# Two-layer hybrid decoder trunk on one core: C's first two score blocks side by side, its last two products with values side by side, and the later turns of x's second half

## The edit

Two `scores` of C and two `pv` of C are glued to each other, C gets four places for turned probabilities, two of them in the token buffer `tok[:, 0]`, and the turns of x's second half are reckoned to start 2.6 us after their load in place of 1.2.

```diff
-P_RING, PT_RING = {"C": 4, "": 4}, {"A": 4, "M": 2, "B": 8, "C": 2}
+P_RING, PT_RING = {"C": 4, "": 4}, {"A": 4, "M": 2, "B": 8, "C": 4}
...
         behind = {"A": 1, "C": 2}.get(branch)
         if behind and len(unglued[branch]) == behind:
             unglued[branch].pop(0).glue(sc)
+        elif branch == "C" and unglued["C"]:
+            held["opening"].glue(sc)
+        held["opening"] = sc
...
-                turn(("x", jobs_needed), came if jobs_needed else [(x_loads[min(c // 2, 2)], 1.2)], c, m, P, dest, "split", gain, l,
+                turn(("x", jobs_needed), came if jobs_needed else [(x_loads[min(c // 2, 2)], 1.2 if c < half else 2.6)], c, m, P, dest, "split", gain, l,
...
         spread(heads_of(l, "C", C_H), c_items, gates_from + 88.0)
+        unglued["C"][0].glue(unglued["C"][1])
...
-        probT_c = part(PT_RING["C"] * C_BLOCKS // TT).rearrange("p (i c) -> p i c", i=PT_RING["C"])
+        probT_c = part(TT * C_BLOCKS // TT).rearrange("p (i c) -> p i c", i=TT)
...
-                        "C": [probT_c[:, i] for i in range(PT_RING["C"])]}
+                        "C": [probT_c[:, i] for i in range(TT)] + [tok[:, 0, i * NW:(i + 1) * NW] for i in range(PT_RING["C"] - TT)]}
```

## The computation

```python
h = rms_norm(x, g_mix[l])
parts = h @ w_in[l]                     # q, k, v of A and C, latents of B, queries of M, 4 gates
o_a = banded_attention(...)             # A: window 128, 8 heads, 2 key heads, a sink per head
o_b = mla_causal_attention(...)         # B: low-rank queries and keys, 8 heads
for g, (win, dil) in enumerate(((128, 1), (512, 4), (2048, 16))):
    o_g, lse_g = dilated_group(...)     # C: 3 groups of 8 heads, keys at a stride
o_c = (softmax(lse) * o_g).sum(groups)
o_m = memory_attention(...)             # M: 4 heads over 256 memory tokens
y = einsum(o, w_branch); x = x + (sigmoid(gate) * y) @ w_out
x = x + relu(rms_norm(x, g_mlp[l]) @ w_up)**2 @ w_down
```

## Baseline

| | |
|---|---|
| median of 3 runs | 1175.85 us (1175.72 to 1176.62) |
| the profiled execution, its own time | 1176.29 us |
| its span | 1174.5 us |
| TensorE busy | 1169.1 us |
| VectorE, ScalarE, GpSimd busy | 820.3, 697.0, 141.5 us |
| read from HBM | 200.41 MB, 172 GB/s over the span |
| start of C's first scores, of its last product, first layer | 246.23 us, 335.46 us |

### Its profile

The page is one execution under the profiler, slowest core; times in us unless marked ns, Lnnn a source line. Parts: engine busy times, 40 slices in busy tenths (PEclk is TensorE's granted clock), DMA queues, the critical chain, the costliest instruction groups (busy, mean ns, idle before and its releaser), DMA issues.

```text
span 1174.5 us, 18431 instructions
## 1 busy us (share of the span) xinstructions
PE 1169.1 (100%) x6792; PEld 1005.3 (86%) x6792; DVE 820.3 (70%) x1309; ACT 697.0 (59%) x1108; POOL 141.5 (12%) x128
## 2 busy tenths in 40 slices
PE   9999999999999999999999999999999999999998
PEld 8888888888888899998888888888888888999897
DVE  6978888887766764454566788989776766545444
ACT  6767866655544474554565677666655545655453
POOL 6212422300000000000011223222000000000000
PEclk9999999999999999999999999999999999999999
DMA  8754446554576655655656554465555665565653
GB/s 281 224 176 142 139 137 196 162 155 147 166 215 201 183 173 190 187 187 190 199 174 197 145 157 120 140 190 170 162 149 157 188 195 174 185 192 183 194 184 103
DMA packets 127926, 205.80 MB, mean 175 GB/s; under 512 B 9126, under 2 KB 50656, under 8 KB 127712
## 3 DMA queue, kind: packets, MB, share of 16 engines
q1 hardware_dynamic: 122432, 194.64, 54.9%
q10 hardware_dynamic: 4720, 8.92, 2.5%
q0 software_dynamic: 688, 1.08, 0.3%
HBM read 200.41 MB, written 2.10 MB: 172 GB/s over the span
## 4 chain that ended last, share of the span: by engine, by line
PE 96%; DVE 1%; DMA 1%; POOL 0%; ACT 0%; issue 0%; DVEq 0%; POOLq 0%; ACTq 0%
PE ps_d L1589 23%; PE ps_d L1591 23%; PE ps_d L1590 23%; PE ps_b L1580 5%; PE ps_b L1581 5%; PE ps_b L1582 5%; PE ps_b L1647 4%; PE ps_b L1620 3%; PE ps_b L1682 3%; PE ps_b L1655 2%; DMA raw<-in_w_in_dram 1%; DVE w_lo L1285 0%; DMA xs<-in_x_dram 0%; POOL root L1017 0%; ACT w_hi L1081 0%
## 5 line engine op out<-in xcount | busy, mean ns | idle before, releaser
L1285 DVE TENSOR_TENSOR w_lo<-raw,w_hi 128x1024 fp32r<-128x1024 f32 (+5 forms) x376 | 449.5, 1201 | 256.9 <-ACT w_hi L1081 255.9
L1081 ACT ACTIVATE w_hi<-raw 128x1024 fp32r<-128x1024 f32 (+5 forms) x376 | 390.6, 1040 | 383.0 <-PE ps_d L1591 299.2
L1589 PE MATMUL ps_d<-w_hi,h_hi 128*128 128x512 f32 (+3 forms) x704 | 279.9, 398 | 0.2 <-DVE w_lo L1285 0.2
L1591 PE MATMUL ps_d<-w_hi,h_lo 128*128 128x512 f32 (+3 forms) x704 | 267.2, 380 | 0.0
L1590 PE MATMUL ps_d<-w_lo,h_hi 128*128 128x512 f32 (+3 forms) x704 | 266.7, 379 | 0.0
L1589 PE MATMUL ps_d<-w_hi,r_hi 128*128 128x512 f32 (+1 forms) x552 | 217.8, 395 | 0.0
L1591 PE MATMUL ps_d<-w_hi,r_lo 128*128 128x512 f32 (+1 forms) x552 | 214.1, 388 | 0.0
L1590 PE MATMUL ps_d<-w_lo,r_hi 128*128 128x512 f32 (+1 forms) x552 | 214.0, 388 | 0.0
L1589 PEld LDWEIGHTS ps_d<-w_hi,h_hi 128*128 128x128 f32 x704 | 132.4, 188 | 25.3 <-issue 2.4
L1591 PEld LDWEIGHTS ps_d<-w_hi,h_lo 128*128 128x128 f32 x704 | 132.2, 188 | 24.9
L1590 PEld LDWEIGHTS ps_d<-w_lo,h_hi 128*128 128x128 f32 x704 | 132.7, 188 | 20.8
(11 more groups left out here) (176 smaller groups left out, 1149.0 us busy)
## 6 DMA issues: line engine op xcount, KB each, us to landing
raw<-in_w_in_dram SPq DMA_DIRECT2D x154, 512.0 KB, 3.8
raw<-in_w_up_dram SPq DMA_DIRECT2D x64, 512.0 KB, 3.7
raw<-in_w_down_dram SPq DMA_DIRECT2D x64, 512.0 KB, 3.7
raw<-in_w_branch_dram SPq DMA_DIRECT2D x32, 512.0 KB, 4.0
raw<-in_m_w_kv_dram SPq DMA_DIRECT2D x16, 512.0 KB, 5.6
raw<-in_w_out_dram SPq DMA_DIRECT2D x16, 512.0 KB, 4.2
early<-in_b_gate_dram ACTq DMA_DIRECT2D x16, 256.0 KB, 4.1
raw<-in_w_in_dram SPq DMA_DIRECT2D x8, 384.0 KB, 3.3
```

Source lines behind the costliest of these rows:

```text
L1081: nc.scalar.activation(unit_in(w_hi, u), unit_in(raw, u), ACT.Copy).then_inc(hi_split, 1)
L1285: nc.vector.tensor_tensor(unit_in(w_lo, u), unit_in(raw, u), unit_in(w_hi, u).bitcast(F32), ALU.subtract).then_inc(lo_split, 1)
L1589: nc.tensor.matmul(o, hi[:, a["c"], cut], wh, start=a["first"], stop=False)
L1591: last = nc.tensor.matmul(o, lo[:, a["c"], cut], wh, start=False, stop=a["last"])
```

## On the chip

The kernel needs nearly the same time, 0.18% less.

The changed kernel takes 1173.91 us (median of 20 runs, 1173.37 to 1175.26), the kernel before beside it 1176.24 (20 runs, 1175.64 to 1178.03). The ratio is 0.9982, 95% interval 0.9975 to 0.9988: 2.1 us less, between 1.4 and 2.9. That is 0.18%, just inside what I had called no difference; 1174.2 had been forecast. The profiled execution took 1173.71 us, its span is 1171.9.

The account below looks back on a forecast made before the run. TensorE's queue without holes was taken as the bound; 2 x (0.44 + 0.37) = 1.62 us less, all else 0, from the median 1175.85 gave 1174.2 us, range 1172.9 to 1176.0.

Parts of the forecast that it names:

- The bound: Whole span: TensorE's queue has no holes, so an edit is worth what it takes out or adds as a wait.
- Scores, 0.44 a layer: C's second score block, joined to the first in both layers: its edges, 1.30 - 0.86 = 0.44 us, go.
- Products, 0.37 a layer: C's last two products with values, side by side in both layers: edges of 0.37 us go.
- The free joint: Between two joined C blocks of one kind: the joint costs nothing, so all of 0.44 and 0.37 is saved; chance 0.50.
- Rival 1: At C's joints: paid like a change of kind, only outer edges go, 0.90 us less, 1175.0 us; chance 0.28.
- Places and passed-over queues, 0: C's four places for turned heads, and the work the moved blocks pass on the engines' queues: no time, 0.
- Turns of x, 0: First layer, turns of x's second half one dense pass later: x landed just in time, so no gain or loss, 0.
- Rival 2: Start, near 15.08 us: x comes late in most runs, up to 1.36 us more gained, 1172.9 us; chance 0.12.
- Rival 3: After the moved blocks: time comes back as a wait a little later, nothing gained, 1175.85 us; chance 0.07.
- rival 4: Behind C's joined scores, 248 to 256 us: clock falls to 1.2 GHz for 24 dense products, 1185.1 us; chance 0.03.

## Looking back

### Why the prediction came out as it did

- **The bound.** TensorE's queue without holes is what the time followed. Every experiment that put work in or took edges out moved it by about that amount, with the scores doubled to 0.3 us of 14. The largest difference is that of the products alone: 0.9 (by the ratio) to 1.05 (by the trace) where 0.74 had been named.
- **Scores, 0.44 a layer.** Measured 0.42 and 0.43. The joined block cost 0.88, not 0.86.
- **Products, 0.37 a layer.** The joint gave 0.37, and 0.05 more came between the turns and the product.
- **The free joint.** Held: 1.96 us where 1.9 to 2.0 had been named, 1.49 where 1.5 had been, and twice the work at all 16 places at the pure price. Rival 1 falls: it had 2.15 and 1.63. The rule of the Trainium skill's "TensorEngine Tiling (Array Packing)", Key Properties, that a change of tile within a mode drains nothing and a change of mode does, agrees in the prices on both sides here: 0.88 for a joined score block against 1.30 alone, and 0.21 for a joint of two kinds; no row shows a drain itself. The rule in "TensorE: Matmul & The Clock Gate", Part 3, by which I had costed a product joint at 0.23 because all rows are used, is not borne out: 0.37 here, and 0.66 us for each of 16 doubled products.
- **The step that missed** is what the joints do to their neighbours, which the sum held at nothing. The stretch before the product is 0.05 shorter in each layer, the joint of C's first product and third scores 0.11 shorter in the first layer and 0.02 longer in the second, and 0.2 went in stretches with the old order, with the products' joint. With the small errors above, 1.62 should have been 2.0. Why the neighbours changed is open.
- **The start of the profiled execution** was a second miss. The span was to be 0.9 to 1.6 us shorter than that execution's; it was 2.6. I had not asked how much of the first 8 us another execution would repeat, and it didn't repeat the 7.53 us up to the full clock (5.31 in the changed kernel's). The forecast of 1174.2 went by the median instead. That it came within 0.3 us of 1173.91 is partly luck: beside the changed kernel the kernel before took 1176.24, 0.39 above the 1175.85 that the sum started from, and that offset some of the 0.4 us that the sum was short.
- **Places and passed-over queues, 0.** Measured 0.1 us for the places, within the scatter; no wait came between 248 and 257 us. Of the two waits that the earlier trace rows puts at 2.0 us, the one of 0.2 stands at 44.53 us and not at the start; nothing hangs on it.
- **Turns of x, 0.** Nothing seen in two comparisons. Rival 2 needed x late in most runs; the kernel with all but the new turns took 1173.95, so it wasn't. The turns stood at 15.53 us and not at the 16.4 that was named, as all of that execution ran 0.9 us ahead there.
- **Rival 3** falls, as the time went and stayed away; **rival 4** too: the granted clock is at the top in all slices, behind 24 score products in a row as well, where dense products again start 0.23 us apart.

The traces show 2.0 us for the change, inside the intervals of both comparisons (2.1 and 1.8). Of these, 1.78 are seen at the joints and next to them; the other 0.2 follow the joint of the products in every trace, and what makes them is not shown.

### What to carry to other kernels

Where one engine's queue has no holes, look at the distances between starts around each change of tile shape: two blocks of the same shape put in one piece save both edges of one, here 0.4 us, while two of different shape save half of that, and less again where the new order leaves other blocks alone. Price the joined block by its columns from a row that has twice as many, and check the next seam as well. Of one profile against another, first see what differs before the first changed instruction, and then compare from there to the end: that gave 0.1 us here, where the intervals of 11 runs leave about 1 us to each side.

### What the runs showed that I had not expected

- At the start the same instructions run at different rates from one execution to the next. The 8 products with the identity took from 1.04 to 1.92 us, and where they took longest the first dense product took 0.78 against 0.50. Dense work begins between 6.74 and 8.13 us. The clock goes with it: the trace's record of the full clock begins between 4.61 and 9.20 us, and in all 14 traces the products with the identity start 0.21 us apart ahead of it and 0.11 behind it. TensorE had been at work since 1.78 us in all of them; what made the clock rise earlier in one than in another is not shown. A clock row of nines, or a granted clock of 1.00 for a stretch of the first 9 us, says nothing here, as time without a record counts as full.
- A DMA of 512 KB issued at the same moment took 7.0 us to land in one execution and 8.6 in another.
- A joint 8 us away from the edit, with no wait in any view, changed by 0.1 us with the edit and in every trace alike. Its cause is open.
